# The rope's two products summed on VectorE instead of GpSimd, in a transformer layer on eight cores

### What is the reference?

```python
def _rms_norm(x, g):
    xf = x.astype(jnp.float32)
    y = xf * lax.rsqrt(jnp.mean(xf * xf, axis=-1, keepdims=True) + EPS)
    return (y * g.astype(jnp.float32)).astype(x.dtype)

def _rope(x, pos):
    ...
    x1, x2 = x[..., :half], x[..., half:]
    return jnp.concatenate([x1 * cos - x2 * sin, x2 * cos + x1 * sin], axis=-1)

# in reference(): sequence 4096, model width 1024, 8 heads of 64
h = _rms_norm(x, norm_mix_g[l])
proj = h @ w_in[l]
...
q = _rope(_rms_norm(q, q_norm_g[l]), pos)
k = _rope(_rms_norm(k, k_norm_g[l]), pos)
attn = _moba_attention(q, k, v).transpose(0, 2, 1, 3).reshape(B, S, ATTN_WIDTH)
pool = _pool_mixer(u, pool_w[l], pool_scale[l])
x = x + jnp.concatenate([pool, attn], axis=-1) @ w_out[l]
h = _rms_norm(x, norm_xattn_g[l])
m = _rms_norm(mem, norm_mem_g[l])
x = x + _cross_attention(h, m, w_xq[l], w_xkv[l], xq_norm_g[l], xk_norm_g[l], w_xo[l])
h = _rms_norm(x, norm_ffn_g[l])
x = x + _conv_ffn(h, w_up[l], conv_w[l], conv_b[l], w_down[l])
```

### What does the change do?

The sum moves from GpSimd's program into VectorE's, directly ahead of the norm's factor. It waits for the sine product's semaphore, and the factor waits for the sum's. GpSimd's program keeps only its DMA issues in this stage.

```diff
-        def rope_add(a, n):
-            pool.wait_ge(v_t2, 8 * a + n + 1)
-            pool.tensor_tensor(T1s[n % 2], T1s[n % 2], T2s[n % 2], op=ALU.add).then_inc(g_add, 1)
-
         def middle(i):
...
             for n in range(4):
                 if ahead:
                     refill("qk", a, n)
-                    if n == 2:
-                        rope_add(a, 0)
-            if ahead:
-                rope_add(a, 1)
             for n in range(4, 8):
...
                 if ahead:
-                    rope_add(a, n - 2)
                     refill("qk", a, n)
             if ahead:
-                rope_add(a, 6)
                 refill("v", a, 0)
-                rope_add(a, 7)
                 refill("v", a, 1)
...
+        def rope_add(a, n):
+            dve.wait_ge(v_t2, 8 * a + n + 1)
+            dve.tensor_tensor(T1s[n % 2], T1s[n % 2], T2s[n % 2], op=ALU.add).then_inc(v_add, 1)
+
         def fin(a, n):
             T1, R2 = T1s[n % 2], R2s[n % 2]
-            dve.wait_ge(g_add, 8 * a + n + 1)
+            rope_add(a, n)
+            dve.wait_ge(v_add, 8 * a + n + 1)
             dve.wait_ge(a_r2, 16 * a + 2 * n + 2)
```

More of the change, by code:

```diff
@@ L366, in build_program @@
                          "v_pl", "v_end", "v_mult"))
[L367 to L371, removed]
+    v_add, v_xadd, v_ht, v_xqd, v_xod, v_empty, v_act, v_own, v_pwt = (
+        sem(n) for n in ("v_add", "v_xadd", "v_ht", "v_xqd", "v_xod", "v_empty", "v_act", "v_own", "v_pwt"))
+    g_sum, g_halo, g_carry, g_mul, g_sq, g_own = (
+        sem(n) for n in ("g_sum", "g_halo", "g_carry", "g_mul", "g_sq", "g_own"))
     loads, first, kept = [], {}, {}
```

### What does the profiler show before the change?

How to read it: one execution, slowest core, us unless ns; L and a number is a source line. 1 busy time by engine, 2 the same in 40 slices (tenths; PEclk the granted TensorE clock), 3 DMA queues, 4 the chain that set the end, 5 groups by cost and what they waited for, 6 DMA issues and landing times.

```text
span 2391.7 us, 45573 instructions; the slowest of 8 cores (2370.4 to 2391.7 us)
## 1 busy us (share of the span) xinstructions
PE 2140.2 (89%) x14006; PEld 1050.9 (44%) x14006; DVE 1384.6 (58%) x2346; ACT 1405.9 (59%) x2318; POOL 626.8 (26%) x757
## 2 busy tenths in 40 slices
PE   5779779997799989999899999999999999998888
PEld 2434335443344434444454444544445444553333
DVE  4455873668626784358824587255772456712484
ACT  4445443654536656467674687656878468883451
POOL 2222560127301371113601055010450102400031
PEclk9879999999999999999999999999999999999999
DMA  9968858478773765635446343563434633334234
GB/s 192 192 175 176 144 100 200 137 155 179 157 211 107 195 176 149 198 96 171 121 140 178 124 142 108 147 185 111 135 105 138 187 102 109 109 103 150 77 127 132
DMA packets 133720, 349.31 MB, mean 146 GB/s; under 512 B 15472, under 2 KB 22384, under 8 KB 133104
## 3 DMA queue, kind: packets, MB, share of 16 engines
q1 hardware_dynamic: 114560, 287.77, 39.2%
q0 software_dynamic: 18928, 58.63, 15.7%
HBM read 354.50 MB, written 48.76 MB: 169 GB/s over the span
## 4 chain that ended last, share of the span: by engine, by line
PE 50%; DVE 14%; issue 13%; POOL 9%; ACT 6%; DMA 5%; SPq 1%; DVEq 0%; POOLq 0%; ACTq 0%
PE dd L767 16%; PE dd L1150 11%; PE dd L1085 6%; POOL SCR L747 5%; PE dd L910 5%; DVE SCR L1660 4%; DVE SCR L1663 3%; PE dd L1106 3%; PE dd L962 3%; DMA kept_d<-WR 2%; DVE HT L1482 2%; ACT PT L1383 1%; POOL SCR L744 1%; POOL SCR L686 1%; POOL SCR L637 1%
## 5 line engine op out<-in xcount | busy, mean ns | idle before, releaser
L767 PE MATMUL dd<-HT,WR 128*128 128x512 bf16 x3216 | 757.0, 383 | 75.0 <-DVE SCR L1663 62.6
L767 PEld LDWEIGHTS dd<-HT,WR 128*128 128x128 bf16 x3216 | 300.8, 99 | 445.3 <-issue 138.1
L1383 ACT ACTIVATE PT<-dd 128x1024 bf16<-128x1024 f32 (+2 forms) x387 | 366.2, 961 | 127.3 <-PE dd L1085 84.8
L1150 PE MATMUL dd<-SCR,WR 128*128 128x512 bf16 x1320 | 321.2, 382 | 6.1 <-DVE SCR L1663 3.8
L1397 ACT ACTIVATE SCR<-dd,VEC 128x512 f32<-128x512 f32 x352 | 273.2, 777 | 68.1 <-PE dd L767 64.3
L1660 DVE SCALAR_TENSOR_TENSOR SCR<-dd,VEC,SCR 128x511 f32<-128x511 f32 x352 | 261.6, 743 | 79.4 <-ACT ZZ L1398 78.0
L1085 PE MATMUL dd<-QTA,KR 80*128 80x512 bf16 x896 | 271.3, 385 | 18.9 <-ACT SCR L1383 7.5
L1663 DVE SCALAR_TENSOR_TENSOR SCR<-dd,VEC,SCR 128x510 f32<-128x510 f32 x352 | 263.4, 748 | 38.2 <-DVE SCR L1660 1.8
L1219 ACT ACTIVATE SCR<-XT 128x512 bf16<-128x512 f32 x128 | 80.8, 631 | 286.1 <-DVE XT L1489 275.9
L637 POOL TENSOR_TENSOR SCR<-SCR 128x512 f32<-128x512 f32 x64 | 83.3, 1301 | 615.7 <-DVE SCR L1503 615.6
L1368 ACT ACTIVATE SCR<-SCR 128x512 f32<-128x512 f32 x176 | 111.7, 635 | 211.2 <-POOL SCR L744 210.4
(11 more groups left out here) (159 smaller groups left out, 2779.7 us busy)
## 6 DMA issues: line engine op xcount, KB each, us to landing
WR<-kept_d SPq DMA_DIRECT2D x207, 512.0 KB, 4.2
WR<-kept_d SPq DMA_DIRECT2D x88, 352.0 KB, 3.5
XS<-xT SPq DMA_DIRECT2D x112, 256.0 KB, 4.4
WR<-w_up POOLq DMA_DIRECT2D x39, 512.0 KB, 7.7
WR<-kept_d SPq DMA_DIRECT2D x73, 256.0 KB, 3.3
XT<-xT SPq DMA_DIRECT2D x64, 256.0 KB, 5.3
yT<-OST SPq DMA_DIRECT2D x64, 256.0 KB, 5.2
kept_d<-WR SPq DMA_DIRECT2D x25, 512.0 KB, 7.0
```

The lines of the kernel that those rows point to most:

```text
L767: mm = pe.matmul(PSB[bank][:, 0:cols], wt[:, k, cc * 128:(cc + 1) * 128], src[:, k, 0:cols], start=(k == 0), stop=(k == KC - 1))
L1150: mm = pe.matmul(PSB[bank], wt[:, k % 11, :], ACTT[:, k, :], start=(k == 0), stop=(k == NC - 1))
L1383: act.activation(PT3[m % 3][:, 0:end], DD[m % 2][:, 0:end], AF.Exp, scale=0.125).then_inc(a_pt, 1)
```

### What were the times without the change?

| | before |
|---|---|
| median of 3 runs | 2388.9 us |
| profiled execution, its own time | 2392.74 us |
| span of its slowest core | 2391.7 us |
| TensorE (PE) busy | 2140.2 us, 89% |
| VectorE (DVE) busy | 1384.6 us, 58% |
| ScalarE (ACT) busy | 1405.9 us, 59% |
| GpSimd (POOL) busy | 626.8 us, 26% |
| chain that ended last | PE 50%, DVE 14%, issue 13%, POOL 9%, ACT 6% |

### What did the forecast say?

TensorE was taken to bound the rope stage except at its two ends. Gains of 0.3 to 0.6 us per end and 0.15 us per head made about 0.6 us x 7, or 4 us: 2388.9 to about 2385 us, within 2375 to 2393.

### What happened to the run time?

Change in run time: -0.25%.

| | before | after |
|---|---|---|
| median of 20 runs each | 2391.45 us | 2388.51 us |
| ratio after to before | | 0.9975, 95% interval 0.9963 to 0.9987 |
| profiled execution, its own time | 2392.74 us | 2385.79 us |
| span of its slowest core | 2391.7 us (core 3) | 2383.6 us (core 1) |
| DVE busy | 1384.6 us | 1424.1 us |

The ratio is worth about 6.0 us, with 3.1 to 8.8 us in its interval. It is taken over undisturbed runs alone, while the medians include four runs of after in which the cores of a die had a lower clock (2518.61 to 2588.8 us); so the medians differ by less.

A forecast was written before the change was run, and what follows sets the result against it.

The forecast's parts named there:

- The time: Whole kernel: about 4 us less, 2388.9 to about 2385 us; chance of staying within 0.5% put at 0.80.
- Waits of VectorE are worth nothing where TensorE works back to back: Middle of the rope stage: shorter VectorE waits gain nothing, which covers most of the 95.9 us waited for GpSimd's sum.
- What VectorE saves at each sum: Wherever VectorE waited for GpSimd's sum: idle 1.58 us replaced by 1.03 us of add and own waits, saving about 0.55 us.
- What TensorE gets of it at a stage's end: Ends of seven stages: last two sums hold back the cross-attention product; earlier sums gain TensorE 0.3 to 0.6 us each.
- The head of the stage: Stage head: two undisturbed norm chunks, add and own wait take 2.27 us, against 2.42 us beside GpSimd; gains 0.15 us.
- The strongest way to the other side: Stage heads: if norm chunks were slow for another cause, the first sum's 0.86 us delays later chunks; about 2392 us.
- the first, transfer-bound stage: First stage, where GpSimd also issues weight loads behind its sums: a little gain may come, no size given.

### Why was the prediction right, and which of its terms were off?

The main cause is one wait of TensorE, once in each of seven stages. The first cross-attention products on VectorE stood behind the norm factors of the last two rope slabs, and those waited 1.58 us each for GpSimd. TensorE needed 4.55 us from the third to the fourth group of scores and needs 3.90 us after the change. Moving the last two sums alone shortened the end of a stage (from the last product of the cross-attention query norm to the last of the eight products) from 17.58 to 16.93 us, as the whole change did; moving the other six left it at 17.58 us.

**The time.** Predicted were 2385 us and no change beyond 0.5%; measured was a ratio of 0.9975 (0.9963 to 0.9987), about 6 us less, with a median of 2388.51 us, inside the range of 2375 to 2393 us. The forecast gain of 4 us lies in the interval of 3.1 to 8.8 us. The forecast started from 2388.9 us, the median of three runs, where twenty gave 2391.45 us. The traces show 4.7 us less in the stages that hold the rope and the cross-attention; their ends are 4.6 us shorter, their heads 1.1 us, and the rest of them 1.0 us longer.

**Waits of VectorE are worth nothing where TensorE works back to back.** That held in the stages. VectorE waited 95.9 us for GpSimd's sum in the kernel before and 8.1 us for its own after, while the kernel gained 6 us. With the six earlier sums on VectorE and the last two on GpSimd, the stage's end stayed at 17.58 us.

**What VectorE saves at each sum.** 0.55 us was estimated from a sum of 0.69 us and two waits of 0.17 us. It was 0.61 us: the time between the sine product and the factor fell from 1.58 to 0.97 us, of which the sum is 0.69 us, the gap ahead of it 0.10 us and not 0.17, and the gap behind it 0.17 us. Both sums together saved 1.23 us.

**What TensorE gets of it at a stage's end.** This term was undersized. It was put at 0.3 to 0.6 us, from a gap of 0.32 us in the value products L950 and two gaps in L962. It measured 0.65 us, all of it in the value products. The gap of 0.32 us was only the visible part. From the third scores to the start of the value products TensorE took 3.52 us and takes 3.04 us, 0.48 us less, and inside them another 0.17 us went: the four products took 1.19 us where they take 1.03 us after the change. The gaps in the output projection L962, which the estimate counted on, were the wrong ones to read: they were 0.38 and 0.22 us and are 0.32 and 0.22 us, since they hang on a later product, which waits for ScalarE. That the gain is capped by TensorE's wait was right: with slab 7's sum alone on VectorE the stage's end gained 0.61 us, with both 0.65 us, and with both left out altogether still 0.65 us, while VectorE stood idle 1.79 us instead.

**The head of the stage.** The idea was right, that the first sum in line on VectorE costs no more than GpSimd's sum cost the norm chunks beside it. The two chunks went from 2.42 to 1.40 us. The gain was put at 0.15 us and was 0.08 us (10.41 to 10.33 us, medians over stages and cores). The side after the change was sized well: two chunks, the sum and a wait were put at 2.27 us, and from the chunks' start to the factor's it was 2.26 us. The side before was read too long: the chunks' row lasts 2.42 us, but the factor behind began 2.34 us after its start, as neighbouring instructions overlap a little in the trace. That GpSimd causes the slow chunk was tested: with one GpSimd sum of a separate buffer put beside the chunks in the kernel after, they took 2.19 us again and the head 0.79 us longer.

The Trainium skill, page "SBUF — State Buffer", section "Who interferes with whom", states that a VectorE instruction with two SBUF inputs contends with a GpSimd instruction that reads SBUF, and calls the shared pair of ports an exclusive lock. The trace agrees: beside each other in the kernel before, the GpSimd sum took 1.64 us (1.27 us elsewhere) and one chunk 1.76 us (0.74 us elsewhere), and that chunk ended 0.55 us after GpSimd's sum did.

**The strongest way to the other side** was that the norm chunks were slow for another reason, which would have made 2392 us. The run with a GpSimd sum added beside them rules it out.

**What stays open.** The interval of the ratio allows 3.1 to 8.8 us, and the stages explain 4.7 us. With the last two sums alone on VectorE the kernel's ratio was 0.9996 (0.998 to 1.0013), with the first six alone 0.9989 (0.9975 to 1.0004). So whole-kernel times do not separate the two, and that the last two sums carry the gain is shown in the stages alone.

One difference that could account for this is on record. Over the executions that the ratios are taken from, the mean granted TensorE clock of all cores was 0.9737 in the kernel before, 0.9739 with the whole change, 0.9717 with the last two sums moved alone and 0.9758 with the first six. Among the executions of the kernel before, a core whose clock was 0.001 lower took about 3 us longer. By that, the lower clock costs the run with the last two sums an estimated 6 us, and the higher one gives as much to the run with the first six; the whole change is worth no more. Whether the edits themselves moved the clock was not tested.

Whether the first, transfer-bound stage gained a little too was not settled: what lies ahead of the first of the seven stages took 134.8 us before and 133.0 us after, and single cores lie between 127.9 and 141.3 us. That the kernel's time follows this way was shown with a larger dose: with a second GpSimd sum ahead of each of the last two, in six stages, the ratio was 1.0096 (1.0067 to 1.0125), 16 to 30 us, where the traces had 15.6 us more in these stages.

### What carries over to other kernels?

Before an operation is moved to shorten an engine's waits, find the one wait of the bounding engine that hangs on it: here two of eight sums carried the gain at the stage's end, and the last one moved alone gave 0.61 of the 0.65 us. Size that wait by the distance between two fixed points on the bounding engine, since a gap ahead of a merged row of pipelined matmuls leaves out what is stretched inside the row. A small helper sum on GpSimd can cost more than its own wait if VectorE works on two SBUF inputs at that time: here 0.79 us at the head of a stage, with nobody waiting for the sum. And compare the granted clocks before a difference of a few tenths of a per cent between whole-kernel times is put down to an edit.

### What did the runs show of the hardware?

A 128x512 f32 sum of two SBUF inputs took 1.27 us on GpSimd and 0.69 us on VectorE. The Trainium skill, page "GPSIMD Engine Reference", section "3.1 Elementwise — side-by-side cycle accounting", gives 1.96 as the ratio for 2048 columns; here it was 1.83 for 512.

The handover showed its own price. VectorE started its factor 1.58 us behind the end of the sine product with GpSimd between, 0.31 us more than the sum itself. With its own sum between it was 0.97 us, 0.28 us more than the sum. Nearly all the saving was thus the faster sum, not the dropped turn between engines.

A GpSimd sum of a 128x512 f32 buffer with itself took less than the sum of two buffers: 1.04 us each time, put ahead of the sums of slabs 6 and 7, while the sum of two buffers right behind it took its usual 1.27 us. In the kernel before, the sums of a buffer with its own shifted columns (L686, up to 527 columns) took 1.06 us. So it was not standing in a row that made the added sum short; its operands are the likely reason, which no run varied alone. It lengthened VectorE's wait by 1.12 us, from 1.58 to 2.70 us, where 1.3 us were expected. Beside the norm chunks the same sum took 1.28 us.
